# Taking a pair's fourth product ahead of the preceding pair's third product on TensorE

**Profile.** The page is one execution under the profiler, slowest core; times in us unless marked ns, Lnnn a source line. Parts: engine busy times, 40 slices in busy tenths (PEclk is TensorE's granted clock), DMA queues, the critical chain, the costliest instruction groups (busy, mean ns, idle before and its releaser), DMA issues.

```text
span 2391.2 us, 33913 instructions; the slowest of 8 cores (2360.1 to 2391.2 us)
## 1 busy us (share of the span) xinstructions
PE 2323.3 (97%) x10664; PEld 1050.6 (44%) x10792; DVE 1613.2 (67%) x2014; ACT 1065.5 (45%) x1355; POOL 156.9 (7%) x218
## 2 busy tenths in 40 slices
PE   5998999998999999999999999999999999999998
PEld 2444344443444444444444444444444444444443
DVE  4665234667458885688657886678846886578835
ACT  4224122322245554556445554455545554355533
POOL 2111110111000000000000000000000000000000
PEclk9999888999999999999999999999999999999999
DMA  8799966899955566355644557455654657445552
GB/s 265 124 176 195 233 145 124 175 195 227 241 174 186 198 224 216 126 203 189 217 152 168 203 184 247 146 187 203 199 182 138 206 183 236 164 139 184 165 180 80
DMA packets 127916, 441.19 MB, mean 185 GB/s; under 512 B 15224, under 2 KB 15352, under 8 KB 127744
## 3 DMA queue, kind: packets, MB, share of 16 engines
q1 hardware_dynamic: 97792, 382.56, 49.9%
q0 software_dynamic: 19152, 37.23, 10.6%
q10 hardware_dynamic: 10800, 19.23, 2.8%
HBM read 402.76 MB, written 73.44 MB: 199 GB/s over the span
## 4 chain that ended last, share of the span: by engine, by line
PE 86%; DVE 5%; DMA 4%; issue 3%; SPq 1%; ACT 1%; DVEq 0%; ACTq 0%
PE ps_z L754 45%; PE ps_z L613 19%; PE ps_z L776 13%; PE ps_z L792 7%; PE ps_z L661 2%; DMA sb_tb<-x 1%; DMA sb_xn<-adaw 1%; SPq L2225 1%; DMA rs<-sb_stat 1%; DVE sb_sb L1413 1%; DMA rec<-sb_sreg 1%; DMA rec<-sb_wreg 0%; DVE sb_sa L1413 0%; DVE sb_t L1696 0%; DMA sb_sb<-rs 0%
## 5 line engine op out<-in xcount | busy, mean ns | idle before, releaser
L754 PE MATMUL ps_z<-sb_sreg,sb_wreg 128*128 128x512 f16 x3072 | 756.2, 379 | 1.1 <-ACT ps_z L1164 0.9
L754 PE MATMUL ps_z<-sb_hT,sb_wreg 128*128 128x512 f16 x2304 | 591.2, 379 | 1.7 <-DVE sb_v L1455 1.2
L754 PEld LDWEIGHTS ps_z<-sb_sreg,sb_wreg 128*128 128x128 f16 x3072 | 299.7, 98 | 365.2 <-issue 6.5
L613 PE MATMUL ps_z<-sb_hT,sb_wreg 128*128 128x512 f16 x1856 | 429.1, 393 | 15.6 <-ACT sb_t L1044 6.6
L754 PEld LDWEIGHTS ps_z<-sb_hT,sb_wreg 128*128 128x128 f16 x2304 | 224.4, 98 | 276.7 <-issue 8.0
L613 PEld LDWEIGHTS ps_z<-sb_hT,sb_wreg 128*128 128x128 f16 x1856 | 186.2, 100 | 250.8 <-issue 77.7
L1206 ACT ACTIVATE sb_t<-ps_z,sb_cvec 128x1024 f32<-128x1024 f32 x144 | 160.3, 1113 | 182.9 <-PE ps_z L754 182.7
L1164 ACT ACTIVATE ps_z<-ps_z 128x512 f32<-128x512 f32 x192 | 111.8, 582 | 157.6 <-PE ps_z L754 157.3
L776 PE MATMUL ps_z<-sb_ya,sb_wreg 128*128 128x512 bf16 x762 | 180.1, 379 | 0.3
L776 PE MATMUL ps_z<-sb_yb,sb_wreg 128*128 128x512 bf16 x721 | 171.9, 379 | 4.0 <-DVE sb_yb L1707 1.5
L792 PE MATMUL ps_z<-sb_wo,sb_mg 128*128 128x512 bf16 x720 | 171.1, 379 | 3.3 <-DVE sb_xn L1676 0.7
(11 more groups left out here) (197 smaller groups left out, 2437.1 us busy)
## 6 DMA issues: line engine op xcount, KB each, us to landing
sb_wreg<-rec SPq DMA_DIRECT2D x192, 896.0 KB, 5.3
sb_xn<-x SPq DMA_DIRECT2D x60, 512.0 KB, 5.6
sb_wreg<-ws POOLq DMA_DIRECT2D x116, 256.0 KB, 8.7
y<-sb_xn SPq DMA_DIRECT2D x57, 512.0 KB, 7.1
sb_g<-xT SPq DMA_DIRECT2D x56, 512.0 KB, 5.9
sb_wreg<-wb SPq DMA_DIRECT2D x112, 256.0 KB, 3.5
sb_xt<-x SPq DMA_DIRECT2D x47, 512.0 KB, 6.4
rec<-sb_wreg ACTq DMA_DIRECT2D x56, 256.0 KB, 7.2
```

What stands on the lines that cost most here:

```text
L613: ins = e.matmul(ps[:, s * 512:(s + 1) * 512], w[:, k, :], src[:, k, s * 512:(s + 1) * 512], start=(k == 0), stop=(k == 7))
L754: ins = e.matmul(ps, w[:, block, k, :], src[:, k, :], start=(new and k == 0), stop=(k == 3), skip_group_check=True)
```

**Starting point.**

| what | value |
|---|---|
| time, median of 3 runs | 2398.55 us (2395.91 to 2405.03) |
| the profiled execution's own time | 2392.78 us |
| its span on the slowest core (core 6) | 2391.2 us |
| spans of the other cores | 2360.1 to 2381.7 us |
| TensorE busy with matmuls | 2323.3 us, 97% |
| VectorE busy | 1613.2 us, 67% |
| ScalarE busy | 1065.5 us, 45% |
| chain that ended last: TensorE's share | 86% |
| of it the products of the seven-product passes (line 754) | 45% |

**Reference program.**

```python
mod = silu(c) @ ada_w + ada_b                       # shift, scale, gate per sequence
h = rmsnorm(x, norm_g) * (1 + scale) + shift
z = h @ w_in + b_in                                 # 1024 -> 8192
a_v, a_g, b_B, b_C, b_v, b_g, m_a, m_b = split(z)   # 1024 columns each
y_a = (multiscale_pool(a_v) - a_v) @ pool_w * pool_scale * silu(a_g)
y_b = b_B * causal_conv3(b_C * b_v) * silu(b_g)
merged = sigmoid(m_a) * (y_a @ w_out_a) + sigmoid(m_b) * (y_b @ w_out_b)
y = rmsnorm(x + gate * (merged @ w_o), final_g)
```

**Change tried.** In steps 2 to 23 of each of the last six passes the two products that belong to earlier pairs trade places: the fourth of pair `i-1` comes directly after the first product of pair `i`, and the third of pair `i-2` after it. In step 1 there is no third product to trade with. ScalarE's and VectorE's instructions, and all waits, are as they were.

```diff
@@ -857,10 +857,10 @@
                     if i == 0 and p > FP:
                         o_part(p - 1, "b", 7, 0)
                         o_part(p - 1, "b", 7, 1)
+                    if i >= 1:
+                        p4(i - 1)
                     if i >= 2:
                         p3(i - 2)
-                    if i >= 1:
-                        p4(i - 1)
                     if n == 0 and r == 2:
                         tail_half(p - 1, 0, 0)
                     elif n == 1 and r == 0:
```

**Estimate beforehand.** The prediction took TensorE to bound the kernel where the change acts. It added 30 us of waits in 132 steps and 5 us for late copies, 35 us in all, and forecast 2434 us, range 2420 to 2452.

**After the run.** Slower: a run takes 1.6% more time than it did.

The kernel got slower: a median of 2445.49 us against 2401.72 us, each of four runs, 43.8 us more, with a ratio of 1.0158 (95% interval 1.0094 to 1.0223). The profiled executions differ by 51.0 us in their spans (2442.2 against 2391.2 us).

What follows compares the result with a forecast made beforehand.

Steps and rivals of the forecast that it cites:

- The bound: In the interleaved steps TensorE is busy for 186.63 of 188.00 us at full clock, so the change is neutral or slower.
- The wait of an ordinary step: Each of 132 steps: the fourth product waits 0.23 us for ScalarE's copy of the seventh's result, 30 us in all.
- The late copies: Four steps a pass where ScalarE's copy starts 0.69 us in, not 0.26: 24 x 0.43 = 10 us, 5 counted.
- the later third product delays VectorE's additions, but they have slack: In the swapped steps, VectorE's additions come later because the third product does, at no cost; no size was given.
- The 5 us: Part counted of 10 us for ScalarE copies starting 0.43 us late in 24 steps, as longer steps may give some back.
- What was left out as harmless on the other side: In the swapped steps, the earlier fourth product lets ScalarE read the full bank sooner, which no one waits for.
- second term: The 5 us counted for steps whose ScalarE copy starts 0.43 us late, added to 30 us for the wait in all steps.

**Why the prediction was right.**

The main cause is the one that was named: in the six passes whose input projection is made by seven products, TensorE's fourth product of a pair must wait until ScalarE has copied what the seventh product left in the same bank of PSUM. TensorE goes through such a pass in steps: a step takes five products of one pair, the seventh last, and in between the fourth and the third product of the two pairs before it. Before, two products (1.73 us) lay between the seventh and the fourth, and the copy ends 0.95 us after the first of the two starts; after the change only one (0.86 us) lies between. That costs 0.23 us in each of 132 steps, 30 of the 49 us that the six passes lost. A kernel in which the fourth product had this short distance while the third came earlier than before lost 28 us in the six passes, close to these 30, and one in which the fourth also followed directly on the first, but two products behind the seventh, lost no such time: the next work began 1.72 us after the first product, which is two products without a gap. So it is the distance and not the order.

- The bound. It was said that TensorE is the limit in these passes, busy for 186.63 of 188.00 us at the full clock, so that nothing could be won. It held: at the same clock it is busy for 182.99 us of such a stretch after the change, and in the trace no step of these passes became shorter.
- The wait of an ordinary step. It was taken from step 1 of the kernel before, which already had the short distance, as 0.23 us, 30 us in all. Measured: 1.95 us from the first product to the one behind the fourth, 0.22 us above two products. In the trace, 132 such waits are 30 us.
- The late copies. In three steps a pass (10, 16 and 22) the copy starts late, and the fourth product, which had slack for that before, no longer has. Here the size was wrong: 5 us were counted, and 16 us were measured. These 18 steps lost 20 us, from 0.80 to 1.33 us each, of which 4 us are the ordinary wait. The step of the prediction that failed is "the later third product delays VectorE's additions, but they have slack". The third product taken in steps 8, 14 and 20 starts a run of some 10 us on VectorE, whose end lets ScalarE go on to those same copies. It came later by the product that was put ahead of it. On average the 18 copies started 0.28 us later in their steps than the others before the change, and 0.91 us later after it: 5 us in all had been there, and 11 us are the third product's delay, put at nothing. With these three steps a pass in the old order the passes lost 35 us and not 49; with the change in them alone the copy two steps on began 1.55 us into its step instead of 0.69, and TensorE waited there.
- The 5 us were right by luck for what was there already. They were reckoned as 24 copies, each 0.43 us late, with half of it given back by longer steps. There are 18 copies, on average 0.28 us late, and nothing was given back.
- What was left out as harmless on the other side, that ScalarE reads the full bank sooner, was harmless: it read it 2.22 us into an ordinary step instead of 2.85, and no row of TensorE had waited for that before.

The forecast of 35 us more was thus the sum of a term that was right (30 for 30) and one that was a third of its size (5 for 16); some 3 us lie in smaller waits. The measured medians differ by 43.8 us; the traced executions, whose slowest cores entered these passes at 691.5 and 691.7 us, by 51.0, of which the passes hold 49 and a single wait for weights 2. The time, 2445.49 us, lay within the range of 2420 to 2452 us because that left room for a second term three times as large, for which no reason had been given.

TensorE did not fill the wait with the third product, which was next in line and ready: in step 10, which began at 1334.05 us, the addition of VectorE that it needs had ended at 1332.14. The Trainium skill, "TensorE: Matmul & The Clock Gate", section "Step-by-step: what each phase is for", says that matmuls stay in program order and that only weight loads are pulled ahead. The trace agrees, and shows that here not even the weight load was: it started at 1274.25 us, 0.11 us after the copy's end. The Trainium skill, "PSUM — Partial Sum Buffer", section "Engine vs sequencer instructions", calls the queues of ScalarE and VectorE strictly first in, first out. The trace agrees: the copy that starts 0.26 us into an ordinary step began 1.34 us into step 10, behind an operation that waited for VectorE.

**What to carry to other kernels.**

Where an engine is full, ask of a new order what distance it leaves between a producer and the consumer on the far side of another engine: here 1.73 us covered a copy that ends at 0.95, and 0.86 did not. A place in the existing code that already has the short distance (here the first step, which lacks one product) gives the size of the wait for nothing. Then look at the other piece that was moved. Here VectorE, which works in order, passed a delay of 0.64 us on unchanged through 10 us of its queue. And a lateness that was harmless while there was slack is paid in full once the slack is gone: here 18 copies, 0.91 us late on average, cost 16 us.

**What the runs showed of the hardware that was not expected.**

- The wait is smaller than the arithmetic of the rows. The copy ends 0.95 us into the step, 0.09 us after the fourth product was due, and the weights' load begins 0.11 us after the copy. In steady work a product's loads lead its matmuls by 0.21 us (1336.84 to 1337.06 us in the trace after the change), which would make the loss 0.41 us; it was 0.22. Behind a wait the lead is 0.04 us (1336.16 to 1336.20 us), and the four loads took 0.56 us where they take 0.74 in steady work.
